# Experts of a mixture in blocks of 64 rows, on two halves of TensorE's columns, with the down product one block behind

## The diff under test

A block has 64 rows. A row of 1,024 numbers is kept as two halves of 512, the first halves on partitions 0 to 63 and the second on 64 to 127, when it is gathered, when it is scaled and when it is added back. In the products the 64 rows are loaded twice: output partitions 0 to 63 (TensorE's first 64 columns) take the first half of the weights' columns and partitions 64 to 127 the second, in matmuls that alternate; gate and up lie side by side in one tensor. TensorE makes gate and up of block j, then the down product of block j - 1, then the transposes of block j's hidden rows. Every expert has at least two blocks, and the splits of the next expert's weights are spread over these two. The table of blocks is made with a block per partition, at most 128 of them.

```diff
-BLK = 128
+BLK = 64
+HALF_D, HALF_FF = D // 2, FF // 2
...
+MIN_BLOCKS = 2
+LAST_BLOCK = SEQ * TOPK // BLK + (EXPERTS - TOPK) * MIN_BLOCKS
+NBMAX = P
...
-    v = big2[:, :].rearrange("p (j e) -> p j e", e=E)
-    ends = be.unsqueeze(1).broadcast_to([P, NBMAX, E])
-    tab_f = w["tab_f"]
-    step.did(dve.tensor_tensor(v, ends, iota(IOTA, NBMAX).unsqueeze(2).broadcast_to([P, NBMAX, E]), ALU.is_le))
...
+    hit, (slot, expert, before) = w["hit"], (w["col"][:, i:i + 1] for i in range(3))
+    step.did(dve.tensor_tensor(hit[:, :], be, jcol[:, :].broadcast_to([P, E]), ALU.is_le))
+    step.settle()
+    step.did(dve.tensor_reduce(expert, hit[:, :], AX.X, ALU.add))
...
+        w["down"] = [sb(f"down_{s}", [P, 2, FC, D], F16) for s in ("hi", "lo")]
...
-        xe = sb("xe", [P, D])
-        xT = [sb(f"xT{s}", [P, DC, P], F16) for s in ("hi", "lo")]
-        act_g = sb("act_g", [P, FF])
-        hid = sb("hid", [P, FF])
-        hidT = [sb(f"hidT{s}", [P, FC, P], F16) for s in ("hi", "lo")]
-        y_out = sb("y_out", [P, D])
-
-        g_ps, h_ps = bank("g_ps"), bank("h_ps")
-        u_ps = [bank(f"u_ps{i}") for i in range(2)]
-        x_ps = [bank(f"x_ps{i}") for i in range(2)]
-        y_ps = [bank(f"ye_ps{i}") for i in range(2)]
+        xe = sb("xe", [P, HALF_D])
+        xT = [sb(f"xT{s}", [P, DC, BLK], F16) for s in ("hi", "lo")]
+        act_g = sb("act_g", [P, HALF_FF])
+        hid = sb("hid", [P, HALF_FF])
+        hidT = [sb(f"hidT{s}", [P, FC, BLK], F16) for s in ("hi", "lo")]
+        y_out = sb("y_out", [P, HALF_D])
+
+        gu_ps, x_ps, h_ps, y_ps = (bank(n) for n in ("gu_ps", "x_ps", "h_ps", "ye_ps"))
+        h2_rows = io["h2"].rearrange("t (h n) -> (t h) n", h=2)
+        x1_rows = io["x1"].rearrange("t (h n) -> (t h) n", h=2)
+
+        lanes = [slice(h * BLK, (h + 1) * BLK) for h in range(2)]
...
+        SPLITS = (((("gate", 0),), (("gate", 1), ("up", 0))), ((("up", 1),), (("down", 0), ("down", 1))))
...
+                for h in range(2):
+                    dst = slots[lanes[h], ds(j, 1), :] if not isinstance(j, int) else slots[lanes[h], j:j + 1, :]
+                    pool.dma_start(dst.rearrange("p a n -> p (a n)"),
+                                   io["slots"][ds(slot, BLK), h * SLOT:(h + 1) * SLOT]).then_inc(slots_in, 16)
...
+            def store(j, n):
+                wait_alone(pool, y_stored, 16 * j + 16, pool_passed)
+                pick(target, j, TARGET, n)
+                wait_alone(pool, y_ready, j + 2, pool_passed)
+                pool.indirect_dma_start(x1_rows, bass.IndirectOffsetOnAxis(ap=target[:, 0:1], axis=0), y_out[:, :], None,
+                                        compute_op=ALU.add).then_inc(y_stored, 16)
...
+            def blk(j):
+                load_slots(j + 3)
+                wait_alone(pool, x_full, j + 2, pool_passed)
+                wait_alone(pool, xe_in, 16 * j + 32, pool_passed)
+                zeroth = isinstance(j, int) and j == 0
+                gather(j + 2, 2 if zeroth else 2 * j + 1)
+                if not zeroth:
+                    store(j - 1, 2 * j + 2)
+                wait_alone(pool, slots_in, 32 * j + 128, pool_passed)
...
+            def rows_hi(j):
+                act.wait_ge(x_full, j + 1)
+                act.activation(xT[0][:, :, :], x_ps[:, :].rearrange("p (k t) -> p k t", k=DC), ACT.Copy).then_inc(x_hi, 1)
...
+                act.activation(act_g[:, :], gu_ps[:, 0:HALF_FF], ACT.Silu, scale=1 / WS).then_inc(act_ready, 1)
+                rows_hi(j + 1)
+                for n, part in early:
+                    split(n, part)
+                act.wait_ge(h_full, j + 1)
+                act.activation(hidT[0][:, :, :], h_ps[:, 0:HALF_FF].rearrange("p (k t) -> p k t", k=FC), ACT.Copy).then_inc(h_hi, 1)
+                for n, part in late:
+                    split(n, part)
...
+            def outputs(j):
+                dve.wait_ge(y_full, j + 1)
                 dve.wait_ge(y_stored, 16 * j + 16)
...
+                dve.scalar_tensor_tensor(out=y_out[:, :], in0=y_ps[:, :], scalar=gate, in1=g2b[:, :],
+                                         op0=ALU.mult, op1=ALU.mult).then_inc(y_ready, 1)
...
+            def blk(j, split, early=(), late=()):
+                zeroth = isinstance(j, int) and j == 0
+                dve.wait_ge(act_ready, j + 1)
+                if not zeroth:
+                    dve.wait_ge(h_full, j)
+                dve.scalar_tensor_tensor(out=hid[:, :], in0=gu_ps[:, HALF_FF:FF], scalar=1 / WS, in1=act_g[:, :],
+                                         op0=ALU.mult, op1=ALU.mult).then_inc(hid_ready, 1)
+                rows_lo(j + 1)
+                for n, part in early:
+                    split(n, part)
+                dve.wait_ge(h_hi, j + 1)
+                dve.tensor_tensor(hidT[1][:, :, :], h_ps[:, 0:HALF_FF].rearrange("p (k t) -> p k t", k=FC), hidT[0][:, :, :],
+                                  ALU.subtract).then_inc(h_ready, 1)
+                if not zeroth:
+                    outputs(j - 1)
+                for n, part in late:
+                    split(n, part)
...
+            def rows_T(j):
+                for c in range(DC // 2):
+                    ins = pe.transpose(x_ps[:, c * P:(c + 1) * P], xe[:, c * P:(c + 1) * P], ident[:, :])
                 ins.then_inc(x_full, 1)
+
+            def hidden_T(j):
+                pe.wait_ge(hid_ready, j + 1)
+                for c in range(FC // 2):
+                    ins = pe.transpose(h_ps[:, c * P:(c + 1) * P], hid[:, c * P:(c + 1) * P], ident[:, :])
+                ins.then_inc(h_full, 1)
+
+            def hidden(j, par):
+
+                pe.wait_ge(x_ready, j + 1)
+                for c in range(DC):
+                    k = c // 2 + DC // 2 * (c % 2)
+                    for rows, low in ((0, 0), (0, 1), (1, 0)):
+                        for h in range(2):
+                            ins = pe.matmul(gu_ps[lanes[h], :], xT[rows][:, c, :],
+                                            keep["gate_up"][low][:, par, k, :, h * HALF_FF:(h + 1) * HALF_FF],
+                                            start=(c == 0 and rows == 0 and low == 0), stop=(c == DC - 1 and rows == 1))
+                ins.then_inc(g_full, 1)
+
+            def products(j, par):
+
+                pe.wait_ge(h_ready, j + 1)
+                pe.wait_ge(y_ready, j + 1)
+                for rows, low in ((0, 0), (0, 1), (1, 0)):
+                    for c in range(FC):
+                        k = c // 2 + FC // 2 * (c % 2)
+                        for h in range(2):
+                            ins = pe.matmul(y_ps[lanes[h], :], hidT[rows][:, c, :], w["down"][low][:, par, k, h * HALF_D:(h + 1) * HALF_D],
+                                            start=(c == 0 and rows == 0 and low == 0), stop=(c == FC - 1 and rows == 1))
+                ins.then_inc(y_full, 1)
...
+                hidden(start, par)
+                pe.wait_ge(xe_in, 16 * start + 32)
+                rows_T(start + 1)
+                if not (isinstance(e, int) and e == 0):
+                    products(start - 1, 1 - par)
+                hidden_T(start)
+                with pe.Fori(1, count) as k:
+                    j = start + k
+                    hidden(j, par)
                     pe.wait_ge(xe_in, 16 * j + 32)
-                    transpose_rows(j + 1, 0)
-                    for k in range(FC):
-                        if k % 2 == 0:
-                            pe.wait_ge(hid_ready, 2 * j + k // 2 + 2)
-                        ins = pe.transpose(h_ps[:, k * P:(k + 1) * P], hid[:, k * P:(k + 1) * P], ident[:, :])
-                    ins.then_inc(h_full, 1)
-                    transpose_rows(j + 1, 1)
-                    pe.wait_ge(h_hi, j + 1)
-                    pe.wait_ge(y_left, j + 1)
-                    pe.wait_ge(y_right, j + 1)
+                    rows_T(j + 1)
                     pe.wait_ge(w_ready["down"], 2 * e + 2)
-
-                    for part, k, low in [(0, k, low) for k in range(FC) for low in range(2)] + [(1, k, 0) for k in range(FC)]:
-                        if part == 1 and k == 0:
-                            pe.wait_ge(h_ready, j + 2)
-                        for c in range(2):
-                            ins = pe.matmul(y_ps[c][:, :], hidT[part][:, k, :], w["down"][low][:, par, k, c * BANK:(c + 1) * BANK],
-                                            start=(part == 0 and k == 0 and low == 0), stop=(part == 1 and k == FC - 1))
-                    ins.then_inc(y_full, 1)
+                    products(j - 1, par)
+                    hidden_T(j)
+                if last:
+                    products(start + count - 1, par)
...
-                with pe.Fori(0, count) as i:
-                    j = start + i
-                    pe.wait_ge(x_ready, 2 * j + 2)
-                    pe.wait_ge(hid_ready, 2 * j + 1)
-
-                    for n, out, cols, full in (("gate", g_ps[:, :], slice(0, FF), g_full),
```

(143 more changed lines are left out.)

153 lines of the change are left out of this document (70 added, 83 removed).

## The computation

```python
MOE_EXPERTS, MOE_TOPK, MOE_FF, MOE_BLK = 32, 2, 512, 128
...
    gate = (w_g * w_e / jnp.sum(w_e, axis=-1, keepdims=True)).reshape(-1)
    eid = (g_idx * MOE_PER_GROUP + e_idx).reshape(-1)
    tok = jnp.repeat(jnp.arange(N, dtype=jnp.int32), MOE_TOPK)
    T = N * MOE_TOPK
    order = jnp.argsort(eid)
    se = eid[order]
    counts = jnp.bincount(eid, length=MOE_EXPERTS)
    start = jnp.cumsum(counts) - counts
    pcounts = (counts + MOE_BLK - 1) // MOE_BLK * MOE_BLK
    pend = jnp.cumsum(pcounts)
    dest = pend[se] - pcounts[se] + jnp.arange(T) - start[se]
    cap = -(-T // MOE_BLK) * MOE_BLK + MOE_EXPERTS * MOE_BLK
    nblk = cap // MOE_BLK
    buf_tok = jnp.zeros((cap,), jnp.int32).at[dest].set(tok[order])
    buf_gate = jnp.zeros((cap,), jnp.float32).at[dest].set(gate[order])
    blk_e = jnp.minimum(jnp.searchsorted(pend, jnp.arange(nblk) * MOE_BLK, side='right'), MOE_EXPERTS - 1)
    xb = h[buf_tok].reshape(nblk, MOE_BLK, D)

    def expert_block(args):
        xe, e = args
        return (jax.nn.silu(xe @ w_gate[e]) * (xe @ w_up[e])) @ w_down[e]

    yb = lax.map(expert_block, (xb, blk_e)).reshape(cap, D)
    return jnp.zeros_like(h).at[buf_tok].add(yb * buf_gate[:, None].astype(h.dtype))
...
        h2_l = rmsnorm(x_lat, norm2_g[i]) * (1 + sc2_l) + sh2_l
...
            x_lat = x_lat + g2_l * hier_moe(h2_l.reshape(-1, D), *moe_args).reshape(h2_l.shape)
    return rmsnorm(x_lat, final_g)
```

## Where the time went without the edit

| | |
|---|---|
| median of 3 runs | 2873.66 us (2871.48 to 2875.88) |
| the profiled execution, its own time | 2875.04 us |
| its span in the profile | 2873.4 us |
| TensorE (PE) busy | 2573.6 us, 90% |
| VectorE (DVE) busy | 1598.9 us, 56% |
| ScalarE (ACT) busy | 1445.1 us, 50% |
| from 2400 to 2500 us: PE, DVE, ACT busy | 95.0, 79.5, 57.0 us |
| from 2400 to 2500 us: granted clock, DMA share, GB/s | 1.00, 1.00, 352 |
| from 2100 to 2200 us: PE, DVE, ACT busy | 98.5, 60.0, 41.8 us |
| from 2100 to 2200 us: granted clock, DMA share, GB/s | 1.00, 0.73, 234 |

### Profiler output for the unedited kernel

The page is one execution under the profiler, slowest core; times in us unless marked ns, Lnnn a source line. Parts: engine busy times, 40 slices in busy tenths (PEclk is TensorE's granted clock), DMA queues, the critical chain, the costliest instruction groups (busy, mean ns, idle before and its releaser), DMA issues. The chain is left out here.

```text
span 2873.4 us, 56511 instructions
## 1 busy us (share of the span) xinstructions
PE 2573.6 (90%) x19498; PEld 1616.5 (56%) x19499; DVE 1598.9 (56%) x2701; ACT 1445.1 (50%) x2127; POOL 911.1 (32%) x568
## 2 busy tenths in 40 slices
PE   6898779999999999999999799945999999999991
PEld 2455446666666666666666455523666565555551
DVE  3567635454545454544545344556666779676863
ACT  3556546465656556565656222215444556444633
POOL 0000025454545545453636200222223223223220
PEclk9999889999999999999999899867999999999996
DMA  7222038686767768585858743446877989887957
GB/s 247 89 89 105 33 76 164 113 157 118 151 121 152 140 128 159 109 159 98 156 104 156 211 140 117 121 158 234 300 234 234 322 296 372 295 294 261 356 170 263
DMA packets 761439, 517.24 MB, mean 180 GB/s; under 512 B 617352, under 2 KB 635144, under 8 KB 761360
## 3 DMA queue, kind: packets, MB, share of 16 engines
q1 hardware_dynamic: 742352, 457.79, 57.8%
q0 software_dynamic: 19040, 58.86, 8.0%
HBM read 307.31 MB, written 59.57 MB: 128 GB/s over the span
## 5 line engine op out<-in xcount | busy, mean ns | idle before, releaser
L858 POOL TENSOR_TENSOR attend_split<-attend_prob,attend_split 128x1024 f16<-128x1024 f32 (+1 forms) x256 | 601.6, 2371 | 572.6 <-ACT attend_split L908 572.6
L901 ACT ACTIVATE attend_prob<-attend_s_ps,attend_neg_max 128x1024 f32<-128x1024 f32 (+1 forms) x384 | 342.9, 896 | 418.5 <-DVE attend_neg_max L986 418.5
L980 DVE TENSOR_REDUCE attend_mx<-attend_s_ps 128x1 f32<-128x512 f32 (+1 forms) x640 | 395.2, 636 | 194.5 <-PE attend_s_ps L1087 179.7
L97 PE MATMUL attend_o_ps<-attend_v,attend_pT 128*128 128x128 f16 x2304 | 394.2, 220 | 7.7 <-DMA attend_pT<-attend_split 7.1
L99 PE MATMUL attend_o_ps<-attend_v,attend_pT 128*128 128x128 f16 x2304 | 394.3, 220 | 0.0
L98 PE MATMUL attend_o_ps<-attend_v,attend_pT 128*128 128x128 f16 x2304 | 394.2, 220 | 0.0
L908 ACT ACTIVATE attend_split<-attend_prob 128x1024 f16<-128x1024 f32 (+1 forms) x256 | 297.2, 1161 | 4.1
L1083 PE MATMUL attend_s_ps<-attend_kThi,attend_qThi 128*128 128x512 f16 (+1 forms) x640 | 229.6, 359 | 22.3 <-ACT attend_prob L901 13.5
L97 PEld LDWEIGHTS attend_o_ps<-attend_v,attend_pT 128*128 128x128 f16 x2304 | 225.6, 98 | 9.9 <-DMA attend_pT<-attend_split 4.6
L1085 PE MATMUL attend_s_ps<-attend_kThi,attend_qTlo 128*128 128x512 f16 (+1 forms) x640 | 229.7, 359 | 0.0
L1086 PE MATMUL attend_s_ps<-krT_hi,qrT 128*128 128x512 f16 (+1 forms) x640 | 229.7, 359 | 0.0
(11 more groups left out here) (284 smaller groups left out, 5494.2 us busy)
## 6 DMA issues: line engine op xcount, KB each, us to landing
shared<-in_w_up SPq DMA_DIRECT2D x64, 1024.0 KB, 9.8
down_raw<-in_w_down SPq DMA_DIRECT2D x64, 1024.0 KB, 9.1
shared<-in_w_gate SPq DMA_DIRECT2D x32, 1024.0 KB, 9.3
gate_raw<-in_w_gate SPq DMA_DIRECT2D x32, 1024.0 KB, 10.3
shared<-in_mod_w SPq DMA_DIRECT2D x8, 2048.0 KB, 7.9
project_x_t<-in_xc SPq DMA_DIRECT2D x9, 1024.0 KB, 8.4
attn<-attend_o_out SPq DMA_DIRECT2D x128, 64.0 KB, 1.6
route_at<-attn SPq DMA_DIRECT2D x16, 512.0 KB, 3.8
```

The lines of the kernel that those rows point to most:

```text
L97: pe.matmul(out, lhs[0], rhs[0], start=first, stop=False)
L858: pool.tensor_tensor(split[part][par][:, 1, :], prob[:, cols[part][0]:cols[part][1]], split[part][par][:, 0, :], ALU.subtract).then_inc(lo ...
L901: act.activation(prob[:, k0:k1], row[:, k0:k1], ACT.Exp, bias=neg_max[:, 1:2], scale=SOFTMAX_SCALE, accum_out=rsum[:, n:n + 1]).then_inc(s ...
L980: step.did(dve.tensor_reduce(mx[:, c:c + 1], s_ps[:, c, 0:SB[c][1]], AX.X, ALU.max))
```

## Forecast, written ahead of the run

TensorE was taken to bound the experts' stage, busy for 95% or more of about 820 us, with other limits close after the change. The stage at 755 us takes 65 us off, the table 8: about 2800 us, range 2735 to 2885.

## Measured

New time over old: 1.0158, so slower.

The changed kernel takes 2919.94 us (median of 4 runs, 2911.47 to 2924.94) against 2873.63 us (4 runs): 1.0158 times the time before, 95% interval 1.0133 to 1.0183. It is slower, where 2800 us was forecast.

A forecast was written before the change was run, and what follows sets the result against it.

The forecast's parts named there:

- 755 us for the stage: Experts' stage after the change: 780 us at the slow end, taken as 755 us because prefetching smooths it.
- the two halves of TensorE's columns run at once: TensorE's matmul pairs in the experts' stage: if the column halves overlap, a pair costs about 0.22 us, a block 7.9 us.
- the 82 estimated: Blocks in the experts' stage: 64 full ones, half a block lost per expert, a few for the minimum of two.
- 8.3 us a block: TensorE's time per new block: 7.9 us of matmul pairs, 8.3 us with six small transposes; 680 us in all.
- the add's ring: y_out is rewritten only after its add into memory lands: about 9.6 us a block while the DMA is loaded, else less.
- the hand-over: Short step in the chain of y_out and its add, beside 8.5 us to landing and 0.74 us for y_out.
- the slow end: Experts' stage with some 38 blocks at 10.3 us and 44 at 8.8 us: 780 us.
- 44 blocks at 8.8 us: Share of the experts' stage's blocks priced at 8.8 us each, beside some 38 at 10.3 us.
- prefetching: In the experts' stage, said to smooth the slow end's 780 us, so that 755 us was taken.
- the blocks of two-block experts: Experts of two blocks need 20 to 21 us of DMA, so about 10.3 us a block.
- The smaller table: The table of blocks, made smaller by the change: saves perhaps 8 us.
- The other side: Adds still landing 10.4 us after issue: 943 us of stage, about 2990 us; or halves in turn, well over 3200; slower 0.19.

## Afterwards

### Why the prediction was wrong

**The measured outcome and its cause.** The kernel went from 2873.63 to 2919.94 us, though TensorE had less to do. The main cause is that the indirect add of each block's result into memory, 47 times before and 80 times now, came onto the path: with it left out the changed kernel took 2818.85 us, 101 us less and 1.8% under the kernel before, while leaving it out of the kernel before changed under 3 us. With it the stage of the experts took 863 us, without it 762 us, and before the change 824 us. The forecast had 755 us for the stage, so the add accounts for nearly all of the error.

**Right: the two halves of TensorE's columns run at once.** A pair of 512-column matmuls starts 0.21 us after the pair before it, where a single one took 0.22 us. The Trainium skill, TensorEngine Tiling (Array Packing), Key Properties, says that different tiles can load weights and multiply in parallel; this trace agrees. With 80 blocks against the 82 estimated, TensorE's work was sized nearly right: 8.3 us a block were forecast, and the last blocks, where nothing else holds them, take 8.65 to 8.97 us.

**Wrong: the period of the add's ring.** The prediction named the ring (y_out is rewritten only after its add lands) and gave it 9.6 us: 8.5 us to landing, 0.74 us for y_out and so 0.36 us for the hand-over. Where VectorE waited for the landing (56 times), y_out began 9.22 us after the add's issue and took 0.75 us, and the next add began 0.88 us after that: 10.85 us. The average block took 10.93 us. The hand-over was 0.87 us in the kernel before already, where it could have been read. The bytes of a block's add halved, but the time from its issue to the step of GpSimd that its landing released went only from 10.73 to 8.89 us. It is long because it runs beside the weights: with their loads cut to 8 KB each it was 5.49 us and the kernel took 2823.41 us. Of the 8.14 us to the end of an add's last data packet, 6.03 us pass before its first one starts; with 32 of the 512 numbers of each row the first one still started at 5.89 us. The Trainium skill, Trainium Kernel Development and Optimization, Key Constraints, says that transfers issued from all queues run on the same 16 DMA engines and interleave; the fall from 8.89 to 5.49 us agrees with it.

**Wrong: a block may be shorter than its ring.** At the forecast's own 9.6 us, 82 blocks are 787 us, more than the 780 us that it named as the slow end and the 755 us that it took. It priced 44 blocks at 8.8 us, on the ground that the ring is shorter where the DMA engines are not loaded, and took off another 25 us for prefetching. The 17 blocks without a split took 10.44 us, and 8.89 us with the add left out. With one y_out, and adds that follow one another, nothing lets the average block be shorter than the ring.

**Wrong: the add was priced as if it held up nothing else.** GpSimd works in order, and each block now puts an add (2.55 us), a gather (1.64 us), two loads of slot lists (0.89 us each) and two small copies (about 0.5 us each) on it. A gather behind an add came late, and in the stage TensorE waited 75.5 us for rows; the granted clock was 0.93 to 0.97 in each 100 us of the stage, where it had been 1.00 in all but the first. With the add gone the wait was 15.5 us and the clock 0.97 to 1.00. With the gathers left out the kernel gained 49 us. With two buffers for y_out and for the targets it gained 17 us at most, as the gather still stood behind the add and TensorE still waited 71.0 us for rows. With the add cut to 32 of 512 numbers VectorE had hardly a landing left to wait for (13.3 us in place of 106.4) and the kernel gained only 44 us. How the other 57 us divide between GpSimd's time for the add and its place ahead of the gather in the DMA queue is open.

**Right in size, for another reason: the blocks of two-block experts.** The forecast gave them 10.3 us, for the bytes that an expert needs. With the add left out, the blocks of experts with just two took 10.27 us and those of the others 9.34 us, where 8.8 us were forecast (the first and the last expert left aside); with it, 11.27 and 10.95 us. But with the weights' loads cut to 8 KB each the former still took 10.25 us, so the weights' bytes do not set them. Every expert splits the next one's weights in its first two blocks: without the add, 62 periods with splits took 10.1 us and 17 without took 8.9 us.

**Wrong, and small: the start.** The smaller table was to save 8 us; instead the first result of the stage came 7.8 us later. In the trace the first gather stands behind a GpSimd write that lasted 9.74 us while VectorE split weights; no run isolated it.

**The other side.** The way to a slower kernel was named, an add that stays at 10.4 us, for 2990 us. The add did get shorter, and the ring was slower than forecast by its landing and its hand-over together. A chance of 0.19 was small for a forecast whose own ring, 9.6 us, already stood above TensorE's 8.3 us.

### What to carry to other kernels

When a block is made smaller, what costs time per block and not per byte stays: price each ring of buffer, issue, landing and hand-over per block, add every hand-over with its measured length, and compare the sum with the new period of the busiest engine, not with the old one. For a ring that had slack (here 10.7 us in 17.9 us), a run of the kernel before without that step says nothing about its cost after. An engine that issues in order, such as GpSimd for indirect transfers, has to be summed over all it does in a block, since one late wait delays everything behind it.

### What was not expected of the hardware

- An indirect add of 128 rows of 2 KB took 8.89 us from its issue to the step of GpSimd that it released, of 4 KB 10.73 us, of 128 bytes 8.35 us, all beside the weights' loads and where GpSimd waited; with little other traffic 5.49 us. Its first data packet starts 6.03 us after its issue, 5.89 us with 128 bytes a row, and 3.22 us with little other traffic.
- GpSimd's instructions are longer in some places than in others: a gather's issue is 1.04 us or 2.53 us, a copy of 128 numbers 0.18 us or 2.31 us, in the same kernel. The long ones looked at stand in the timeline while VectorE splits weights, most of all the write of 9.74 us beside four splits that end 8.88 us after they start; no run tested this.
- After 3.12 us without work, a group of eight down-product matmuls lasted 1.92 us; after another block's transposes, without such a gap, 1.05 us.
